# Layer norms: turned sums before the variance on 16 columns, six tiles recentred on GpSimd, the rejoining of x moved behind the feed-forward loop

**Profiler page.** One profiled execution on the slowest core, in us unless ns is written; L12 is line 12 of the kernel. 1 busy time (PEld: TensorE's weight loads), 2 busy tenths in 40 slices (PEclk: granted clock), 3 DMA queues, 4 the chain that ended last, 5 costly groups with the idle time before them and its releaser, 6 DMA issues.

```text
span 2526.0 us, 32296 instructions
## 1 busy us (share of the span) xinstructions
PE 2424.8 (96%) x11118; PEld 1871.2 (74%) x11118; DVE 1149.5 (46%) x1587; ACT 690.9 (27%) x1242; POOL 1898.6 (75%) x1553
## 2 busy tenths in 40 slices
PE   7989989999999999899999999999999999999998
PEld 6755768888877843678888777767888877678886
DVE  6576563330261477643322474555322645553323
ACT  2166233330021157233320133144010231450101
POOL 8703578888877753698888799735999998359995
PEclk9999999999999999999999999999999999999999
DMA  4201122222222210122222232201222222112222
GB/s 175 84 9 43 51 75 100 98 93 100 92 75 100 85 41 1 67 100 91 100 97 95 75 113 100 84 34 59 100 97 94 92 100 85 41 53 99 99 99 84
DMA packets 57547, 207.11 MB, mean 82 GB/s; under 512 B 6512, under 2 KB 6896, under 8 KB 57200
## 3 DMA queue, kind: packets, MB, share of 16 engines
q1 hardware_dynamic: 55872, 199.87, 22.2%
q10 hardware_dynamic: 1584, 5.96, 0.6%
HBM read 203.71 MB, written 2.10 MB: 81 GB/s over the span
## 4 chain that ended last, share of the span: by engine, by line
PE 76%; DVE 10%; POOL 7%; issue 4%; ACT 2%; DMA 1%; POOLq 0%; DVEq 0%; ACTq 0%; SPq 0%
PE bank L719 21%; PE bank L721 20%; PE bank L720 20%; POOL w_hi L2526 4%; PE bank L813 4%; PE bank L768 3%; POOL w_lo L2529 3%; PE bank L841 2%; PE bank L867 2%; PE bank L888 1%; DVE branch_lo L1842 1%; DVE moving_lo L1842 1%; DVE x L2168 1%; DVE work L1882 1%; PE bank L906 1%
## 5 line engine op out<-in xcount | busy, mean ns | idle before, releaser
L2526 POOL TENSOR_TENSOR w_hi<-ring,unit 128x512 fp32r<-128x512 f32 x750 | 846.4, 1129 | 497.3 <-PE bank L721 357.0
L2529 POOL TENSOR_TENSOR w_lo<-ring,w_hi 128x512 fp32r<-128x512 f32 x750 | 1010.6, 1347 | 58.7
L719 PE MATMUL bank<-moving_hi,w_hi 128*128 128x512 f32 x1962 | 776.3, 396 | 26.8 <-DVE moving_lo L2137 12.3
L721 PE MATMUL bank<-moving_hi,w_lo 128*128 128x512 f32 x1962 | 768.8, 392 | 0.0
L720 PE MATMUL bank<-moving_lo,w_hi 128*128 128x512 f32 x1962 | 768.7, 392 | 0.0
L719 PEld LDWEIGHTS bank<-moving_hi,w_hi 128*128 128x128 f32 x1962 | 371.5, 189 | 116.9 <-issue 25.7
L720 PEld LDWEIGHTS bank<-moving_lo,w_hi 128*128 128x128 f32 x1962 | 371.4, 189 | 78.8 <-issue 1.9
L721 PEld LDWEIGHTS bank<-moving_hi,w_lo 128*128 128x128 f32 x1962 | 371.1, 189 | 78.4
L2473 DVE TENSOR_TENSOR region<-region,bank 128x512 f32<-128x512 f32 x64 | 39.7, 682 | 278.4 <-PE bank L721 278.4
L719 PE MATMUL bank<-hid_hi,w_hi 128*128 (+1 forms) x352 | 137.7, 391 | 0.0
L1780 ACT ACTIVATE region<-bank 128x512 f32<-128x512 f32 x64 | 38.1, 598 | 363.4 <-PE bank L721 363.4
(11 more groups left out here) (299 smaller groups left out, 3441.1 us busy)
## 6 DMA issues: line engine op xcount, KB each, us to landing
ring<-in_weights SPq DMA_DIRECT2D x375, 512.0 KB, 3.2
x<-in_x_t ACTq DMA_DIRECT2D x4, 512.0 KB, 8.4
out<-region SPq DMA_DIRECT2D x8, 256.0 KB, 2.2
region<-in_tables ACTq DMA_DIRECT2D x1, 1312.0 KB, 9.3
region<-in_tables ACTq DMA_DIRECT2D x1, 1024.0 KB, 5.7
region<-in_p_t ACTq DMA_DIRECT2D x2, 512.0 KB, 4.9
region<-in_tables SPq DMA_DIRECT2D x1, 320.0 KB, 10.4
small_w<-in_small_w ACTq DMA_DIRECT2D x1, 320.0 KB, 5.9
```

The lines of the kernel that those rows point to most:

```text
L719: pe.matmul(bank, lhs[0], rhs[0], start=start, stop=False, skip_group_check=True)
L721: return pe.matmul(bank, lhs[1], rhs[0], start=False, stop=stop, skip_group_check=True)
L2526: pool.tensor_tensor(w_parts[0][:, s, at], ring[:, s, at], unit[:, 0:1].broadcast_to([P, BLK // 2]), ALU.mult).then_inc(split_hi, 1)
L2529: pool.tensor_tensor(w_parts[1][:, s, at], ring[:, s, at], w_parts[0][:, s, at].bitcast(F32), ALU.subtract).then_inc(split_ready, 1)
```

**Starting point.**

| | before |
|---|---|
| median of 3 runs | 2528.85 us |
| lowest and highest | 2526.66 and 2528.97 us |
| profiled execution, its own time | 2527.82 us |
| profiled execution, span | 2526.0 us |
| TensorE busy | 2424.8 us (96%) |
| VectorE busy | 1149.5 us (46%) |
| ScalarE busy | 690.9 us (27%) |
| GpSimd busy | 1898.6 us (75%) |

**Computes.**

```python
def layer_norm(x, g, b):
    mu = jnp.mean(x, axis=-1, keepdims=True)
    var = jnp.mean(jnp.square(x - mu), axis=-1, keepdims=True)
    return (x - mu) * lax.rsqrt(var + LN_EPS) * g + b

# conv_ffn: (gelu(conv3(x @ w_gate)) * (x @ w_up)) @ w_down
for i in range(2):
    y = mixer_ab(x, ...) if i % 2 == 0 else mixer_c(x, ...)
    x = layer_norm(ALPHA * x + y, ln_mix_g[i], ln_mix_b[i])
    f = conv_ffn(x, ffn_w_gate[i], ffn_w_up[i], ffn_conv_w[i], ffn_conv_b[i], ffn_w_down[i])
    x = layer_norm(ALPHA * x + f, ln_ffn_g[i], ln_ffn_b[i])
    x = x + jax.nn.sigmoid(x @ ple_w_gate[i]) * (p[i] @ ple_w_proj[i])
```

**Change tried.** VectorE turns the sums of the tiles and of their squares in blocks of 32 by 32, and then works out variance, root (on ScalarE) and inverse on 128 x 16 instead of 128 x 512; one turn back spreads the inverse. GpSimd recentres six of the eight tiles instead of four. ScalarE runs a root on one column ahead of the variance. In the norms ahead of the feed-forward part, rejoining x and the low part of p move from in front of the feed-forward loop to behind it, and the next residual waits for the rejoined x. At the start, ScalarE copies the four banks of values out ahead of the sines and the exponential of the setup, no longer after them.

```diff
-CENTRED = 4
+CENTRED = 2
@@ ScalarE, setup and mixer_a
+                values(range(4), ("vA", 3), lambda i: v_ab[:, i, :], lambda i: psum[i])
+
                 act.wait_ge(setup_dve, SETUP["rest"])
                 act.activation(sin_a, rest[:, 0, :], ACT.Sin)
...
             def mixer_a():
-                values(range(4), ("vA", 3), lambda i: v_ab[:, i, :], lambda i: psum[i])
@@ ScalarE, scaled_ahead
+                if i % 2:
+                    act.wait_ge(x_joined, i // 2 + 1)
@@ ScalarE, norm_squares
                 act.activation(drift, psum[5][:], ACT.Copy, scale=1.0 / D).then_inc(drift_ready, 1)
-                act.wait_ge(drift_ready, i + 1)
-                act.activation(drift_sq, drift, ACT.Square).then_inc(drift_squared, 1)
+                act.activation(table_in[:, 1:2], col("eps_ln"), ACT.Sqrt)
                 act.wait_ge(variance, i + 1)
-                act.activation(std[:, 0, :], std[:, 1, :], ACT.Sqrt, bias=col("eps_ln")).then_inc(std_ready, 1)
+                act.activation(std_16[:, :], var_16[:, :], ACT.Sqrt, bias=col("eps_ln")).then_inc(std_ready, 1)
@@ VectorE, residual
+                if i % 2:
+                    dve.wait_ge(x_joined, layer + 1)
@@ VectorE, norm
-                early = 1 if i % 2 else 2
-                for n in range(early):
-                    centre(n)
-                dve.wait_ge(drift_squared, i + 1)
+                blocks_of = lambda tile: tile.rearrange("p (b r) -> p b r", r=32)[:, :, 0]
+                link(dve.transpose(std[:, 1, :], drift))
+                centre(0)
+                link(dve.tensor_tensor(drift_16[:, :], blocks_of(std[:, 1, :]), blocks_of(std[:, 1, :]), ALU.mult))
                 dve.wait_ge(summed, T["summed"][("ln", i)])
-                dve.scalar_tensor_tensor(out=std[:, 1, :], in0=psum[7][:], scalar=1.0 / D, in1=drift_sq, op0=ALU.mult,
-                                         op1=ALU.subtract).then_inc(variance, 1)
-                for n in range(early, CENTRED):
-                    centre(n)
+                link(dve.transpose(rstd[:, 0, :], psum[7][:]))
+                dve.scalar_tensor_tensor(out=var_16[:, :], in0=blocks_of(rstd[:, 0, :]), scalar=1.0 / D, in1=drift_16[:, :],
+                                         op0=ALU.mult, op1=ALU.subtract).then_inc(variance, 1)
+                centre(1)
                 dve.wait_ge(std_ready, T["std"][("ln", i)])
-                inverse(rstd[:, 0, :], std[:, 0, :], slice(0, P))
+                link(dve.reciprocal(inverse_tmp[:, :], std_16[:, :]))
+                link(dve.transpose(rstd[:, 0, :], inverse_tmp[:, :].unsqueeze(2).broadcast_to([P, S // 32, 32])))
...
-                dve.wait_ge(parts_ready, T["parts"][("ln", i, KD - 1)])
+                if i % 2:
+                    dve.wait_ge(parts_ready, T["parts"][("ln", i, KD - 1)])
+                    join_parts()
+
+            def join_parts():
                 for n in range(KD):
                     hi, lo = both(moving, np.s_[:, n, :])
-                    dve.tensor_tensor(x[:, n, :], hi.bitcast(F32), lo.bitcast(F32), ALU.add)
+                    ins = dve.tensor_tensor(x[:, n, :], hi.bitcast(F32), lo.bitcast(F32), ALU.add)
+                return ins
@@ VectorE, feed_forward
-                lower(("p", layer), both(p_parts, np.s_[:, :, :]), p_in_t)
                 with dve.Fori(0, KF // 2) as it:
...
+                join_parts().then_inc(x_joined, 1)
+                lower(("p", layer), both(p_parts, np.s_[:, :, :]), p_in_t)
```

More of the change, by code:

```diff
@@ L438, in build @@
         inverse_tmp = sb("inverse_tmp", [P, S // 32])
+        drift_16, var_16, std_16 = (sb(name, [P, S // 32]) for name in ("drift_16", "var_16", "std_16"))
         cmp_negmax = sb("cmp_negmax", [P, 16])
@@ L517, in build @@
         z_ffn = place(16, KD, S)
-        square_sum, late_sum, drift, drift_sq = (place(120 + 2 * j, S) for j in range(4))
+        square_sum, late_sum, drift = (place(120 + 2 * j, S) for j in range(3))
         square_late = place(0, 4, S)
@@ L579, in build @@
         square_added, late_summed, variance = sem("square_added"), sem("late_summed"), sem("variance")
-        drift_squared, drift_ready, recentered = sem("drift_squared"), sem("drift_ready"), sem("recentered")
+        x_joined = sem("x_joined")
+        drift_ready, recentered = sem("drift_ready"), sem("recentered")
         conv_mid, conv_done, gelu_done, hid_ready = (sem("conv_mid"), sem("conv_done"), sem("gelu_done"),
```

**Forecast.** TensorE was taken to set the time almost everywhere, so gains came from its waits: 2.9 + 1.0 + 2.4 + 1.2 = 7.5 us off, giving 2521.3 us, with a range of 2517.5 to 2524.8.

**After the run.** Run time stayed within half a per cent, down by 0.16%.

The changed kernel took 2524.57 us against 2528.98 us, medians of 14 runs each. The ratio of the runs is 0.9984 with a 95% interval of 0.9976 to 0.9992: 4.0 us less, with 2.0 to 6.1 us as bounds. The forecast was 7.5 us less, 2521.3 us.

The account below looks back on a forecast made before the run.

Parts of the forecast that it names:

- the four terms: TensorE's waits: 2.9 us at the start, 1.0 in norms 0 and 2, 2.4 from rejoining x, 1.2 in norms 1 and 3.
- the copy of the values at the start: Kernel start: copied first, the first bank of values is free near 35.0, taking about 2.9 us off TensorE's 3.65 us wait.
- the rejoining of x behind the feed-forward loop: Head of the feed-forward loop: moving the rejoining behind it removes TensorE's 1.2 us wait in each layer, 2.4 us.
- the two norms ahead of the feed-forward part: Norms 0 and 2: a shorter VectorE chain to the first split tile gains 0.5 us each, 1.0 together.
- the other two norms: Norms 1 and 3: two fewer recentrings against one more turn release TensorE's banks earlier, about 0.6 us each, 1.2 together.
- The step that failed: Layer norms: GpSimd's two more recentred tiles fall into its idle time, so no cost was counted for them.
- The bound of 0.38 us for a small operation: Norm 0 on VectorE: 1.08 us for a 16-column reciprocal and a turn of 0.70 leave at most 0.38 per small operation.
- The chain counted without contention: Norms 0 and 2, mean to first scaling: 4.5 us by the bound, about 4.2 if small operations take half, against 4.78.
- The strongest way to a slower kernel: Behind the feed-forward loop: rejoining delays the next residual, TensorE waits 2 x 11.57 us, 2544 us; slower was given 0.03.

**Why the prediction was wrong.**

The forecast was 7.5 us less, 2521.3 us, as the sum of four gains. The kernel became 4.0 us faster (ratio 0.9984, 0.9976 to 0.9992). The direction was right, and so were the waits that the change touches. Two of the four terms were too small (the copy of the values at the start, and the rejoining of x behind the feed-forward loop), one had the wrong sign (the two norms ahead of the feed-forward part), and one came to nothing (the other two norms). That the total came out no further from the forecast is luck: the rejoining gave about 3.9 us more than forecast, and the norms lost 4.0.

**The main cause of the shortfall: the layer norms lose, and GpSimd's recentring is why.** The forecast counted 1.0 us of gain in the two norms ahead of the feed-forward part and 1.2 us in the other two. With the norm part of the change alone the kernel was 4.0 us slower than before (ratio 1.0016, 1.0007 to 1.0025), and TensorE's wait for the first split tile grew from 6.2 to 8.2 us. In these runs a VectorE instruction that takes both inputs from SBUF was held up while GpSimd's recentring, which reads SBUF, ran beside it. The new chain puts one such instruction on the path, the product of the turned means on 128 x 16: 1.23 us where the forecast bounded it by 0.38. And six recentrings last 7.84 us instead of 4.96 for four, so that they cover the first two scalings, which also read two tiles in SBUF: 3.10 us instead of 1.44. With GpSimd's recentring left out of the changed kernel (which then no longer computes the norm), the product took 0.17 us, the two scalings 1.42, TensorE's wait fell from 8.2 to 5.4 us in these norms, and the kernel took 2512.2 us instead of 2524.6. With four tiles on GpSimd again instead of six, its recentring ended ahead of the scalings and these took 1.42 us, but the product still 1.22; the two recentrings more on VectorE cost 1.2 us, and the kernel took 2523.8 us. So moving the two tiles won nothing that can be told from the noise, and the hold-up of the product is there with four tiles on GpSimd as with six.

**The step that failed** was to put GpSimd's two more tiles at nothing, because they fall into its idle time, and with it the price of VectorE's chain beside them. They do fall into idle time: GpSimd still stands idle for 11.84 us behind the six. But what an instruction costs was asked of its own engine only. The bound of 0.38 us for a small operation came from a reciprocal, which has one input and is not held up: in the changed kernel it took 0.24 us. The chain counted without contention was about right: 4.2 us forecast (its terms, three turns, two recentrings and three small operations at half of the bound, add up to 4.0), 4.04 measured without the recentring, 4.78 before, 5.34 in the changed kernel. The profile before had the sign: the eight additions that rejoin x, each with two inputs in SBUF, took 11.57 us in norm 0 beside GpSimd's splitting, 1.45 each, while the quickest of the same additions in that profile took 0.68 us.

The Trainium skill, "SBUF — State Buffer", section "Who interferes with whom", says that a VectorE instruction with two SBUF inputs contends with a GpSimd instruction that reads SBUF, and one with at most one SBUF input, outside the two-port modes, does not. The traces agree: 1.23 against 0.17 us for the product, while recentrings fed from PSUM stayed at 0.69 us and the turns at 0.71 us with and without GpSimd.

**The two other norms** were to gain 0.6 us each, since the recentrings release TensorE's banks earlier. The wait there grew from 2.7 to 3.1 us: the same held-up product stands ahead of the second recentring. Without the recentring on GpSimd it was 1.9 us, about the gain that was forecast. (A later wait in the gated term of norm 3, for GpSimd's split weights, was 0.74 us before and 0.19 in the changed kernel, but it was also 0.19 with the start alone changed, so it is not the norms' doing.)

**The start was right in kind, and too small in size.** Copying the values ahead of the sines was to give 2.9 us. The wait fell by just that, from 3.65 to 0.74 us. But TensorE then also kept its higher clock, which the forecast left out: before, the granted clock was 0.50 from 38 to 40 us (0.79 on average from 34 to 42) and the first matmuls behind the wait came every 0.43 us instead of 0.23; with this part alone the clock was 1.00 from 34 to 42 us and TensorE was 4.15 us ahead after seven matmuls. By the times this part alone gave 3.5 us (ratio 0.9986, 0.9977 to 0.9995), which does not exclude 2.9; the trace tells the two apart.

**Moving the rejoining of x** was counted at 2.4 us, the wait of 1.2 us a layer. Alone it gave 6.3 us (ratio 0.9975, 0.9965 to 0.9985), 2.6 us a layer by the trace. The missing half is the same contention seen from the other side: the rejoining adds two tiles in SBUF, and GpSimd's splitting of weights beside it took 3.14 us a half block (2.37 with the rejoining moved away), where TensorE needs one in 2.72. So TensorE fell behind in steps of 0.2 to 0.4 us that the list of waits does not name.

By the times the parts sum to -3.5 + 4.0 - 6.3 = -5.8 us, with 2.3 to 2.5 us of uncertainty on each, against -4.0 measured. The strongest way to a slower kernel, that the next residual waits for the rejoined x, did not come about: behind the first loop VectorE was done with the rejoining and the low part of p at 585.3 us and stood idle for 42.35 us until the residual.

What stays open: in the profiled execution of the changed kernel 1 us of the lead was lost between the last norm and the end (3.0 us ahead, then 2.0), with no part of the change there. TensorE lost 0.9 us near 1640 us and 0.9 near 2148, and won some elsewhere. At both places its granted clock was 0.57 over 4 us, and 1.00 at the same place of the kernel before. Why the clock fell there in this execution is not shown. The loss lies within the spread of executions, 2522.5 to 2526.5 us.

**What to carry to other kernels.**

Before work is moved to an engine because it is idle there, ask which instructions of the neighbour will run beside it, and what these read. Here a VectorE instruction on 16 columns with both inputs in SBUF took about as long as a whole GpSimd instruction beside it, 1.23 us instead of 0.17, while recentrings with one input in PSUM stayed at 0.69 us. And a wait of TensorE is worth more than its length where a lower clock follows it: taking 2.9 us off the wait at the start put TensorE 4.15 us ahead.

**What the runs showed of the hardware.**

- A VectorE product on 128 x 16 took 1.23 us beside GpSimd's recentring, about as long as one recentring (1.27 us), and 0.17 us without it. The stride of 32 elements was the same in both, so it is not what made the product slow.
- GpSimd was held up as well: beside the rejoining of x on VectorE its two instructions for a half block took 1.49 and 1.62 us, without it 1.03 and 1.30 us.
- After a wait of 3.65 us the matmuls came every 0.43 us for the first 2.7 us, after one of 0.73 us every 0.23 us from the second on.
- In norm 0 the granted clock came back from 0.50 to 1.00 at about 331 us in both kernels, though TensorE had started again at 326.91 us in one and at 325.45 in the other: the earlier start ran 1.5 us more at the lower level.
